# Merge to queries in three groups of tiles instead of two

**Profile.** How to read it: one execution, slowest core, us unless ns; L and a number is a source line. 1 busy time by engine, 2 the same in 40 slices (tenths; PEclk the granted TensorE clock), 3 DMA queues, 4 the chain that set the end, 5 groups by cost and what they waited for, 6 DMA issues and landing times.

```text
span 4529.6 us, 67474 instructions
## 1 busy us (share of the span) xinstructions
PE 4048.1 (89%) x23702; PEld 3552.1 (78%) x23702; DVE 3415.2 (75%) x6080; ACT 1586.6 (35%) x2615; POOL 1932.9 (43%) x1099
## 2 busy tenths in 40 slices
PE   6999999755899999999889999997558999999996
PEld 5967889744798988988779577897448988899885
DVE  2417246889799999999953362477988999999998
ACT  2237222256432332333232462222662333323331
POOL 1210310000587777877622003000007877788774
PEclk9999999888999999999979999998889999999998
DMA  5320665433999999999854116553349999999996
GB/s 224 134 90 1 234 225 193 168 113 92 346 403 392 398 394 372 405 396 396 318 205 156 56 55 248 200 214 140 101 132 391 396 390 398 383 386 401 393 392 243
DMA packets 343860, 1197.47 MB, mean 264 GB/s; under 512 B 27393, under 2 KB 125745, under 8 KB 278129
## 3 DMA queue, kind: packets, MB, share of 16 engines
q1 hardware_dynamic: 89072, 561.55, 32.1%
q0 software_dynamic: 151168, 552.73, 31.4%
q10 hardware_dynamic: 103424, 80.74, 5.4%
HBM read 1085.08 MB, written 109.84 MB: 264 GB/s over the span
## 4 chain that ended last, share of the span: by engine, by line
DVE 35%; PE 33%; DVEq 9%; POOL 9%; issue 8%; DMA 4%; ACT 2%; ACTq 0%; SPq 0%; POOLq 0%
PE PS L781 9%; DVE acc L2311 6%; PE PS L790 6%; PE PS L791 6%; PE PS L792 6%; DVE ring_lo L2281 5%; POOL got_a L756 4%; POOL got_b L756 4%; DVEq L2303 3%; DVE spare L2311 3%; DVEq L2288 3%; PE PS L785 2%; PE PS L953 2%; DMA ring<-weights 2%; DVE got_b L2308 2%
## 5 line engine op out<-in xcount | busy, mean ns | idle before, releaser
L1597 ACT CAST ring_hi<-ring 128x2048 fp32r<-128x2048 f32 x256 | 489.6, 1913 | 1266.3 <-DMA ring<-weights 1266.3
L756 POOL DMA_INDIRECT got_a<-u_rows,sidx x256 | 440.1, 1719 | 1152.2 <-DMA gate_matrix<-stg 1057.7
L790 PE MATMUL PS<-hT_hi,ring_hi 128*128 128x384 f32 x2048 | 687.8, 336 | 21.4 <-DVE ring_lo L2281 21.4
L792 PE MATMUL PS<-hT_hi,ring_lo 128*128 128x384 f32 x2048 | 687.5, 336 | 0.0
L791 PE MATMUL PS<-hT_lo,ring_hi 128*128 128x384 f32 x2048 | 686.7, 335 | 0.0
L790 PE MATMUL PS<-ring_hi,W_hi 128*128 128x512 f32 x1536 | 607.6, 396 | 53.2 <-DVE W_lo L2297 52.9
L791 PE MATMUL PS<-ring_lo,W_hi 128*128 128x512 f32 x1536 | 604.5, 394 | 0.0
L792 PE MATMUL PS<-ring_hi,W_lo 128*128 128x512 f32 x1536 | 603.9, 393 | 0.0
L2281 DVE TENSOR_TENSOR ring_lo<-ring,ring_hi 128x2048 fp32r<-128x2048 f32 x256 | 585.2, 2286 | 4.2 <-ACT ring_hi L1597 4.2
L756 POOL DMA_INDIRECT got_b<-u_rows,sidx x256 | 442.3, 1728 | 127.1 <-issue 69.8
L756 POOL DMA_INDIRECT got_b<-v_rows,sidx x256 | 419.6, 1639 | 161.0 <-DVE acc L2311 87.1
(11 more groups left out here) (369 smaller groups left out, 8472.2 us busy)
## 6 DMA issues: line engine op xcount, KB each, us to landing
ring<-weights SPq DMA_DIRECT2D x412, 1024.0 KB, 7.8
G<-gate_matrix SPq DMA_DIRECT2D x128, 384.0 KB, 9.2
gate_matrix<-stg ACTq DMA_DIRECT2D x10, 4096.0 KB, 15.9
gate_splits<-mhi ACTq DMA_DIRECT2D x24, 1024.0 KB, 10.2
gate_splits<-ring_lo SPq DMA_DIRECT2D x24, 1024.0 KB, 10.0
ring_lo<-gate_splits SPq DMA_DIRECT2D x24, 1024.0 KB, 7.3
mhi<-gate_splits SPq DMA_DIRECT2D x24, 1024.0 KB, 4.8
gate_matrix<-stg ACTq DMA_DIRECT2D x2, 3584.0 KB, 21.9
```

Of the source, the lines that this page charges most:

```text
L756: pool.indirect_dma_start(out=got[n % GB], out_offset=None, in_=u_rows[:, :] if phase % 2 == 0 else v_rows[:, :], in_offset=bass.IndirectO ...
L790: mm(out, a_hi, b_hi, start=first, stop=False)
L792: return mm(out, a_lo, b_hi, start=False, stop=final)
L1597: nc.scalar.copy(ring_hi[s][:, :], ring[:, s, :]).then_inc(hi_ready, 1)
```

**Old kernel.**

- median of three runs: 4537.59 us (4535.87 to 4550.47)
- the profiled execution, time: 4531.4 us
- the profiled execution, span: 4529.6 us
- busy share: TensorE, VectorE, ScalarE, GpSimd: 89%, 75%, 35%, 43%
- memory traffic: 1197.47 MB, mean 264 GB/s
- chain that ended last: VectorE 35%, TensorE 33%

**Computes.**

```python
# token mixer, after the three branches
y = jnp.einsum('bsnc,ncd->bsnd', branches, lp['w_branch'])
gates = jax.nn.sigmoid(gz.reshape(b, s, N_BRANCH, D_MODEL))
out = jnp.sum(gates * y, axis=2) @ lp['w_out']
...
x = layer_norm(DEEPNORM_ALPHA * x + g1 * mix, lp['ln_g'][0], lp['ln_b'][0])
h = layer_norm(x) * (1.0 + sc2) + sh2
...
# peer_ffn
q = (x @ lp['peer_wq']).reshape(t, PEER_HEADS, 2, PEER_HALF)
sc = jnp.einsum('thpd,hpnd->thpn', q, lp['peer_subkeys'])
sv, si = lax.top_k(sc, PEER_TOPK)
cand = sv[:, :, 0, :, None] + sv[:, :, 1, None, :]
top_v, top_p = lax.top_k(cand, PEER_TOPK)
experts = jnp.take_along_axis(cidx, top_p, axis=-1)
gates = jax.nn.softmax(top_v, axis=-1)
```

**Modification.** Three groups are made: tiles 0 and 1, tiles 2 and 3, tile 4. The second group carries the picks of tiles 0 and 1, the third those of tiles 2 and 3. The third group reads gate halves, branch weights, output weights and query weights again (26 more slots per layer in the stream's order, 12 of them halves read back, and 12 high halves beside them). The queries of tile 4 stand between the quads of the first expansion, whose picks are already there; only the pick of tile 4 remains between expansions.

```diff
-TILES = ((0, 1, 2), (3, 4))
-FIRST = (0, 3)
-COLS = (3 * P, 2 * P)
+TILES = ((0, 1), (2, 3), (4,))
+FIRST = (0, 2, 4)
+COLS = (2 * P, 2 * P, P)
...
+                def early_scores(grp):
+                    t0, t1 = TILES[grp - 1]
+                    j0 = 8 * (grp - 1)
...
+                    ln_turn(1, xn2, (t0, t1), t0)
+                    pe.wait_ge(hT_ready, layer_at(l, N_HT, NT + 2 * t0 + 2))
                     for k in range(4):
+                        query(query_slot(grp, k), j0 + k, slice(t0 * P, t1 * P))
...
+                    score_early(t0)
+                    pe.wait_ge(mg_done, layer_at(l, N_MG, 24 * grp + 4))
+                    for k in range(4):
+                        query(query_slot(grp, k), j0 + 4 + k, slice(t1 * P, t1 * P + P))
+                    pe.wait_ge(q_ready, layer_at(l, N_Q, j0 + 8))
+                    score_early(t1)
...
-                for j in range(24):
-                    merge(1, j)
...
-                project_out(1)
-                ln_turn(1, xn2, TILES[1], FIRST[1])
-                pe.wait_ge(hT_ready, layer_at(l, N_HT, N_HT))
-                wait_slot(pe, l, SUB)
-                queries(WQB, 8, slice(3 * P, T))
+                for grp in (1, 2):
+                    for j in range(24):
+                        merge(grp, j)
+                        if j == 3:
+                            early_scores(grp)
+                        if grp == 1 and j in (8, 12):
+                            tokens_first((j - 8) // 4)
+                    project_out(grp)
...
+                    for k in range(len(asked)):
+                        if k == 0:
+                            pe.wait_ge(hT_ready, layer_at(l, N_HT, N_HT))
+                        query(asked[k], 16 + k, slice(4 * P, T))
+                        quads(k + 1)
...
-                for j in range(24):
-                    gated(1, j)
...
-                for n in range(25, 32):
-                    hidden(n)
-                chosen(2, set_c, idx[:, 2, :]).then_inc(idx_ready, 1)
+                for group in (1, 2):
+                    for j in range(24):
+                        gated(group, j)
+                        if j == 3:
...
+                            for n in range(8):
+                                hidden(group, n)
+                        if 5 <= j < 13:
+                            hidden(group, j + 3)
+                        if j == 13:
+                            hidden(group, 16)
+                        if j == 14:
+                            hidden(group, 17)
+                            hidden(group, 18)
+                        if 15 <= j < 18:
+                            hidden(group, j + 4)
+                    merged_lo(group, 6)
+                    merged_lo(group, 7)
+                    out_and_norm(group)
...
                 expand(0)
-                with dve.Fori(1, ND) as t:
-                    pick(t + NS, idx[:, 2, :], l * ND + t + 1).then_inc(idx_ready, 1)
-                    expand(t)
+                expand(1)
+                pick(4, idx[:, 2, :], l * ND + 3).then_inc(idx_ready, 1)
+                expand(2)
```

More of the change, by code:

```diff
@@ L41 @@
 T = NT * P
-TILES = ((0, 1, 2), (3, 4))
-FIRST = (0, 3)
-COLS = (3 * P, 2 * P)
+TILES = ((0, 1), (2, 3), (4,))
+FIRST = (0, 2, 4)
+COLS = (2 * P, 2 * P, P)
+GROUPS = range(3)
 HEADS = 8
@@ L65 @@
 MERGE_A, OUT_A = 37, 55
-MERGE_B, WQA, MERGE_B2, OUT_B, SUB, WQB, PEER = 59, 62, 66, 81, 85, 86, 90
+GROUP = {1: 59, 2: 85}
+SUB, WQC, PEER = 111, 112, 116
+MERGE_B = GROUP[1]
 NB = KEYS // 2
@@ L74, in merge_slot, with query_slot @@
         return MERGE_A + n
-    return MERGE_B + n if n < HALF else MERGE_B2 + n - HALF
+    return GROUP[group] + n + (0 if n < HALF else 4)
+def query_slot(group, k):
+    return GROUP[group] + HALF + k
 def out_slot(group, k):
-    return (OUT_A, OUT_B)[group] + k
+    return OUT_A + k if group == 0 else GROUP[group] + 22 + k
 POSITION = [n % RING for n in range(MERGE_A)] \
@@ L85 @@
     + [(3, 0, 1, 2)[(n - MERGE_B) % RING] for n in range(MERGE_B, SUB)] + [3] \
-    + [(1, 2, 0)[(n - WQB) % 3] for n in range(WQB, PEER)] + [n % RING for n in range(2 * NB)]
+    + [(1, 2, 0)[(n - WQC) % 3] for n in range(WQC, PEER)] + [n % RING for n in range(2 * NB)]
 FILLS = [POSITION.count(p) for p in range(RING + 1)]
-N_STD = 13
+N_STD = 14
 N_MOD = 24
@@ L106 @@
 N_BR = NT
-N_MG = 48
+N_MG = 72
 N_OUT = 20
 N_SPLITS = 12
[L110 to L113, removed]
+N_MHI = 24
+N_OLO = 12
+N_MT = 3 * KC
+N_Q = 20
 NS = 2
@@ L163, in group_of @@
 def group_of(t):
-    return 0 if t in TILES[0] else 1
+    return next(g for g in GROUPS if t in TILES[g])
 def out_step(group, k):
-    return (0, 4 * len(TILES[0]))[group] + len(TILES[group]) * k
+    return 4 * FIRST[group] + len(TILES[group]) * k
 def layer_at(l, per_layer, n):
@@ L233, in trunk @@
         hT_lo, _ = at("hT_lo", [KC, T], ht_at, F32R)
-        h_hi = [at("h_hi_a", [KC, COLS[0]], x_at, F32R)[0], at("h_hi_b", [KC, COLS[1]], x_at + KC * COLS[0], F32R)[0]]
+        h_hi = [at(f"h_hi{g}", [KC, COLS[g]], x_at + KC * FIRST[g] * P, F32R)[0] for g in GROUPS]
         def of_group(name, chunks, offset, dt=F32):
-            a, t = at(name + "_a", [chunks, COLS[0]], offset, dt)
-            b, t = at(name + "_b", [chunks, COLS[1]], t, dt)
-            return [a, b], t
+            parts, t = [], offset
+            for g in GROUPS:
+                a, t = at(f"{name}{g}", [chunks, COLS[g]], t, dt)
+                parts.append(a)
+            return parts, t
         def of_tile(pair, t):
@@ L289, in trunk @@
         fT_hi, _ = of_group("fT_hi", 4, f_at, F32R)
-        mT_hi = [[h[g][:, c, :] for h in (brT_hi, fT_hi) for c in range(4)] for g in range(2)]
+        mT_hi = [[h[g][:, c, :] for h in (brT_hi, fT_hi) for c in range(4)] for g in GROUPS]
         gate1, _ = at("gate1", [2, D], tmp_at + 3840)
@@ L324, in trunk @@
         idxT, o = at("idxT", [3, P], o)
+        small_b = o
         pw, o = at("pw", [8, TOPK], o)
         pm, o = at("pm", [16], o)
-        qT2_a, _ = at("qT2_a", [8, COLS[0]], k_at)
+        qT2_early = {g: at(f"qT2_early{g}", [8, COLS[g - 1]], k_at + KC * FIRST[g - 1] * P)[0] for g in (1, 2)}
+        idx_next, t = at("idx_next", [3, P], small_b)
+        assert t <= slab_floats
         keys_a, _ = at("keys_a", [HEADS, P], f_at)
@@ L538, in trunk @@
         last_use += [(f1_full, N_F, N_F)] * 2
-        for g in range(2):
+        for g in GROUPS:
             merges = []
@@ L547, in trunk @@
             else:
-                last_use += merges[:HALF] + [(q_full, N_Q, 4 + k + 1) for k in range(4)] + merges[HALF:] + outs
+                last_use += merges[:HALF] + [(q_full, N_Q, 8 * g - 4 + k + 1) for k in range(4)] + merges[HALF:] + outs
         last_use += [(sc_full, NT, NT)]
-        last_use += [(q_full, N_Q, 8 + k + 1) for k in range(4)]
+        last_use += [(q_full, N_Q, 16 + k + 1) for k in range(4)]
         assert len(last_use) == PEER
@@ L641, in _ @@
                                      ).then_inc(keys_full, 16)
[L642 to L652, removed]
+                    for group in (1, 2):
+                        for half in range(6):
+                            if n == merge_slot(group, 3 * half + 1) and half:
+                                load_hi(l, group, 2 * half)
+                            if n == merge_slot(group, 3 * half + 2):
+                                load_hi(l, group, 2 * half + (1 if half else 0))
+                        if n == query_slot(group, 0):
+                            load_hi(l, group, 1)
                     if n in split_of[1]:
-                        load_lo(l, split_of[1][n])
+                        load_lo(l, 1, split_of[1][n])
+                    elif n in split_of[2]:
+                        load_lo(l, 2, split_of[2][n])
                     else:
@@ L1052, in merge @@
                     elif j % 2 == 0:
[L1053 to L1054 removed]
+                        wait_slot(pe, l, split_slot(group, g))
+                        pe.wait_ge(mhi_full[g % 2], 16 * (l * N_SPLITS + (group - 1) * (N_SPLITS // 2) + g // 2 + 1))
                     wg_hi = mhi[g % 2][:, :].rearrange("p (c n) -> p c n", c=KC)
@@ L1122, in score_early, with query @@
                             last = mm(PS[:, 2048 + 1024 * p + h * P:2048 + 1024 * p + h * P + P],
-                                      qT2_a[r, h, t * P:t * P + P], keys_a[r, h, :], start=True, stop=True)
+                                      queried[r, h, i * P:i * P + P], keys_a[r, h, :], start=True, stop=True)
                     last.then_inc(sc_full, 1)
-                def queries(slot, j0, toks):
+                def query(slot, j, toks):
                     size = toks.stop - toks.start
-                    for k in range(4):
[L1131 to L1139, removed]
+                    wait_slot(pe, l, slot)
+                    if j < 16 and j % 8 >= 6:
+                        pe.wait_ge(q_ready, layer_at(l, N_Q, j - 1))
```

(182 more changed lines are left out.)

121 lines of the change are left out of this document (49 added, 72 removed).

**Forecast.** The prediction took the kernel as bound in turns, merges by TensorE and picks outside them by VectorE. Each layer gains 138 us and pays 168, so 30 us slower, 60 over two layers: 4598 us, range 4530 to 4700.

**After the run.** The edit cost 2.4% of the run time.

The changed kernel takes 4646.05 us (median of four runs, 4638.95 to 4656.84), the kernel before in the same comparison 4538.68 us. The ratio is 1.0236, with a 95% interval of 1.0212 to 1.0259: slower by some 107 us.

A forecast was written before the change was run, and what follows sets the result against it.

The forecast's parts named there:

- 138 us gained: Per layer, what leaves the path: first group, its output projection, second group's queries, late queries and one pick; about 138 us.
- 168 paid: Per layer, what comes: third group about 133 us, its output and norm about 27, tile 4's queries 8; about 168 us.
- The first group at two tiles, forecast 30 us less: First group's merges, three tiles to two: up to 50 us saved, 30 counted because of two waits of about 20 us.
- Its projection and norms, forecast 11 us less: First output projection, after the first group's merges: gains about 11 of its 55 us per layer.
- The second group, forecast 15 us less: Second group: its second batch of queries, twice the 14.55 us of one tile, is halved; 15 us less per layer.
- Late queries and one pick gone (82 us): Between the mixers and the expert stage: late queries (38 us) and one pick (44 us) leave the path per layer.
- queries of the last tile between the expansion's quads added (8 us): First expansion: the queries of tile 4 between its quads add 8 us per layer.
- Two picks of about 42 us ... about 133 us: Third group: 20 us of turns and queries, two picks, 10 of gating, six last merges at some 3 us; about 133 us.
- a 128-column product of split halves might cost as much as a 256-column one, or more: Third group's merges: narrow products may cost as much as wide ones, lengthening the merges; sets the range's upper end, 4700 us.

**Why the prediction was right, and what it missed.**

**Main cause.** A third pass of merges for one single tile costs more than all that the regrouping takes off the path, and it ran at half of TensorE's clock for about half of its length in the first layer and for more than two thirds of it in the second. It took 157.9 us in the first layer and 175.7 in the second, and its projection and norm 25.0 and 23.7 more, against some 135 us and 131 us gained elsewhere in the layers. Of the 107 us lost some 61 are the clock: with the pass's gate products streamed over 256 columns in place of 128, which is twice the work in them, the kernel took 4585.35 us in place of 4646.05, and the pass 136 and 137 us at a clock of 0.97 and 0.96 in place of 0.75 and 0.65. The other 49 us (4585.35 against 4536.21 before, in the same comparison) are the price of the pass at full clock.

**Direction and sum: right.** I had forecast 138 us gained and 168 paid in each layer, 60 us slower in all and 4598 us; measured were 4646. With the pass at full clock the loss was 24.6 us a layer (49.1 / 2), where I had 30. That these two agree so well is in part luck: my 130 us of net gain (138 less the 8 of the last queries) met 135 and 131 only because the first group and its projection gained more than I had counted and the second group and the stage behind it less, and my 133 us for the pass came from a sum of VectorE's work, whose picks turned out to add only 13 us.

**The first group at two tiles, forecast 30 us less: right way, too small.** It gained 44.5 and 41.9 us. I had let the stores of low halves, which must land before their slot is filled again, take 20 us of the 50 us that two tiles in place of three could save. They do hold the group up: the chain of waits after has two such places in the first layer, a store of 9.62 us with a load of 8.97 behind it, and one of 13.77 with 11.39. But there are only these two in 24 merges. Memory traffic in this stretch went to 342 GB/s from 251.

**Its projection and norms, forecast 11 us less: 17.7 and 17.2.** The norms of a third tile went too; how much of the 17 us they are wasn't measured by itself.

**The second group, forecast 15 us less: 7.1.** The second batch of queries is half as long, as said. Part of the gain turned into waits: the merges behind the queries wait for VectorE, which is in the first pick until the group's eighth step, and TensorE's waits for VectorE grew from 3.7 to 6.8 us. TensorE's busy time in the group fell by 10 us (148.7 to 138.7 in the first layer) and not by 15, at a clock of 0.99 and 0.98 in place of 1.00. What else is in that difference stays open.

**Late queries and one pick gone (82 us), queries of the last tile between the expansion's quads added (8 us): 66 us net in place of 74.** The first expansion takes 57 us against some 42 before. It is TensorE's now (50.16 us busy, VectorE 40.05), since four query blocks of 3.57 us stand among its quads, and VectorE waits 10.9 us for TensorE there.

**"Two picks of about 42 us ... about 133 us": the step that failed.** The third pass took 158 and 176 us. My sum had VectorE bound it and took TensorE's merges at full clock, "at some 3 us" each. They took 3.57 us at full clock and 6.83 us at half, and at 6.83 TensorE bounds the pass: 60 us of unbroken TensorE work at 0.50 in the first layer, 120 in the second. At full clock the pass took 136 us, 3 more than forecast, but not for the reason given: with the picks of both tiles left out and the products wide, it still took 123 us, with TensorE busy for 115 of them. So the picks, which I had put at 84 us of the path, add 13. I had named that a 128-column product of split halves might cost as much as a 256-column one, or more; it does (0.11 us against 0.12, start to start), and that is where the 3.57 us come from. That the clock could fall to half and stay there I had not named.

**Was it the picks' stops, or the narrow products?** Both, one after the other: in the second layer each fall comes behind a stop of TensorE, and with narrow products behind it the clock stays down. With the picks left out and the products narrow, TensorE ran merges at 1.00 for 21 us without a break, waited 1.73 us for a half read back, and was at 0.50 from about 3170 us on, busy for 10.00 of every 10 us; the kernel took 4625.83 us. With the picks in and the products wide, there were stops of up to 4.1 us and two falls a group at most, and the clock was back at 1.00 within some 7 us, 0.97 and 0.96 in all. With only the first twelve merges wide, the second layer's clock dipped at the same place and was 0.50 from there to the end of the pass; in the first layer it fell, rose and fell again (pass 140.6 and 153.6 us). With wide products and no picks no stop was longer than 1.44 us and it was 1.00 throughout. So taking away VectorE's stops is worth 20 us of the 107 (4646.05 - 4625.83), since the reads still stop TensorE; making the products wide is worth 61. Whether narrow products would hold 1.00 through the whole pass without any stop, no run shows. The Trainium skill ("TensorE: Matmul & The Clock Gate", section "What's actually happening") says that the clock is throttled by default and that recent activity of TensorE releases it. The trace bears that out only in part: TensorE was busy for 10.00 of every 10 us, and the clock stayed at 0.50. The same page, section "Why this matters for your kernels", advises for matmuls of a thin M to keep the loop over K together or to pad M, since the clock else swings with every tile of K. No run here changed the loop; here the columns that stream were padded, and that helped with the stops left as they were.

**Was it the added memory reads?** Hardly. The kernel with wide products reads the same bytes and is 61 us faster, and in the slow part of the pass the traffic is 180 GB/s where the first group's merges reach 342. As stops they matter more: with narrow products the clock fell behind a wait of 1.73 us for a half read back. At full clock with the picks left out, reads of some 8 us stand in the chain, and TensorE stood idle for them 4.9 us in the first layer and 4.1 in the second. A run with lighter reads alone wasn't made, so their whole share in the last 49 us stays open.

**What to carry to other kernels.**

Splitting a batch once more repeats everything that doesn't shrink with the batch. Before one counts what it hides, take the price of one narrow product: the third pass has half the columns of the second and takes 3.57 us a merge against 4.60, not half. And for any stretch of narrow products read the granted clock beside the busy time. A TensorE that is 98% busy at 0.52 is a reason to look for the short stop ahead of the fall, and to try wider products behind it, even with columns that nobody reads.

**What the hardware showed that I had not expected.**

- Products of split halves (fast fp32) start 0.11 to 0.12 us apart at full clock, with 128 columns as with 256: half the columns save a tenth of the time here. Plain fp32 products scale instead: 128 records took 14.57 us at 128 columns, 27.91 us at 256.
- With merges of 128 columns TensorE stayed at half clock through 60 us and 120 us of unbroken busy time. The same merges ran at 1.00 for 21 us without a break (with the picks left out) until a stop of 1.73 us. Plain fp32 products of 128 columns, the queries, ran at 1.00 for 10 us and more. Which property of the narrow product matters no run here separates.
- At half clock the same products start 0.21 us apart, and so do those of 256 columns: in the changed kernel's first group, at about 503 us, where the clock had dipped to 0.54.
- Doubling the columns of the gate products in one stretch made the kernel 61 us faster.
